# Slot table by one-hot products, and the first expert prepared during the shared expert's down products

## The edit

The slot table is no longer scattered to DRAM. For every four assignments of each token, VectorE makes two one-hot arrays (slot within a tile, number of the tile), ScalarE and GpSimd scale the second by the gate's high part, by the token and by the gate's low part, and TensorE sums the products in PSUM bank 7. These are 16 jobs "tb" of four products each, two behind each of seven shared products and two behind the first down pair. The gates of one row tile are now made at the "tb" job. Each row tile's store has a semaphore of its own and is issued by ScalarE's queue; expert 0's weights are split and its rows gathered between down products; expert 1's weights are loaded after the last "tb". The two buffers of split weights change places.

```diff
-        gu_parts = [over(f"gate_up_parts{b}", A, 8192) for b, A in enumerate((A_HG, A_O))]
+        gu_parts = [over(f"gate_up_parts{b}", A, 8192) for b, A in enumerate((A_O, A_HG))]
...
+        iota_f = part(A_W + 3584, P)
+        hot_row = [part(0, 4, P, of=m) for m in row_one_hot]
+        hot_tile = [part(A_QK + 7168 + 512 * r, 4, P) for r in range(2)]
+        hot_val = [part(0, 4, 3, P, of=m) for m in one_hot_values]
...
+            else:
+                job("tb", 2 * n - 2)
+                job("tb", 2 * n - 1)
         for t in range(TT):
             for half in range(2):
                 job("sd", t, half)
+            if t == 0:
+                job("tb", 2 * TT - 2)
+                job("tb", 2 * TT - 1)
 
         def emptier(j):
...
+                if b:
+                    wait_filled(sp, "tb", 2 * TT - 1)
                 load_gate_up(b, b)
                 load_down(b, b)
-            for t in range(TT):
-                sp.wait_ge(acc_half, 2 * t + 2)
-                sp.dma_start(out[P * t:P * t + P, :], x2[:, t, :]).then_inc(acc_out, 16)
             for b in range(2):
...
+                elif kind == "tb":
+                    u = j[1]
+                    pe.wait_ge(hot_ready, u + 1)
+                    pe.wait_ge(hot_gate, u + 1)
+                    pe.wait_ge(hot_pool, u + 1)
+                    for q in range(4):
+                        last = mm(ps[7][:, 0:3 * P], hot_row[u % 2][:, q, :],
+                                  hot_val[u % 2][:, q, :, :].rearrange("p v i -> p (v i)"),
+                                  u == 0 and q == 0, u == 2 * TT - 1 and q == 3, True)
...
+                elif kind == "tb":
+                    u = j[1]
+                    act.wait_ge(hot_ready, u + 1)
+                    act.wait_ge(gates_ready, 2 * (u // 2) + 2)
+                    for q in range(4):
+                        s = 4 * u + q
+                        ins = A(hot_val[u % 2][:, q, 1, :], hot_tile[u % 2][:, q, :], ACT.Identity,
+                                scale=gate_hi[:, s:s + 1].bitcast(F32))
+                    ins.then_inc(hot_gate, 1)
+                elif kind == "sd" and j[2]:
+                    t = j[1]
+                    act.wait_ge(acc_half, 2 * t + 2)
+                    act.dma_start(out[P * t:P * t + P, :], x2[:, t, :]).then_inc(acc_out[t], 16)
+                    if t == 2:
+                        wait_filled(act, "su", 1, 1)
+                        weights_hi(0, 0, False)
+                    if t == 4:
+                        act.wait_ge(tab_ready, 3)
+                        for b in range(2):
+                            gather_index(b, b, False)
                 elif kind == "sg":
                     _, f, half = j
                     A(a_sh[:, f, BANK * half:BANK * half + BANK], pb[:, :], ACT.Silu).then_inc(act_evac, 1)
 
...
-            act.wait_ge(acc_out, 16 * (TT + 1))
-            weights_hi(0, 0, False)
+            act.wait_ge(acc_out[2], 16)
+            move_xT(0, 0)
+            gather_index(2, 0)
             weights_hi(1, 1, False)
             down_hi(0, 0, False)
-            act.wait_ge(tab_in, 16)
-            for b in range(2):
-                gather_index(b, b, False)
-            move_xT(0, 0)
-            gather_index(2, 0)
+            act.wait_ge(acc_out[4], 16)
             silu(0, 0, False)
+            act.wait_ge(acc_out[3], 16)
             move_xT(1, 1)
             gather_index(3, 1)
+            act.wait_ge(acc_out[5], 16)
...
+            def gates_of_slots(t):
 
                 wide = [P, TOPK, NE]
-                for t in range(TT):
-                    mine = s8[:, TOPK * t:TOPK * t + TOPK]
-                    if t >= 2:
-                        dve.wait_ge(pay_ready, t - 1)
-                    step(V(eqb[:, t % 2], bc(r_sl[:, t:t + 1, :], wide), bc(mine.unsqueeze(2), wide), ALU.is_equal))
-                    step(V(eqb[:, t % 2], eqb[:, t % 2], bc(r_gate[:, t:t + 1, :], wide), ALU.mult))
-                    dve.tensor_reduce(pay[:, TOPK * t:TOPK * t + TOPK, 1], eqb[:, t % 2], AX, ALU.add
-                                      ).then_inc(pay_ready, 1)
+                at = slice(TOPK * t, TOPK * t + TOPK)
+                step(V(eqb[:, 0], bc(r_sl[:, t:t + 1, :], wide), bc(s8[:, at].unsqueeze(2), wide), ALU.is_equal))
+                step(V(eqb[:, 0], eqb[:, 0], bc(r_gate[:, t:t + 1, :], wide), ALU.mult))
+                step(dve.tensor_reduce(gate8[:, at], eqb[:, 0], AX, ALU.add))
+                dve.tensor_copy(gate_hi[:, at], gate8[:, at]).then_inc(gates_ready, 1)
+                dve.wait_ge(gates_ready, 2 * t + 1)
+                V(gate_lo[:, at], gate8[:, at], gate_hi[:, at].bitcast(F32), ALU.subtract).then_inc(gates_ready, 1)
+
+            def one_hots(u):
+
+                wide = [P, 4, P]
+                at = slice(4 * u, 4 * u + 4)
+                if u == 0:
+                    dve.wait_ge(iota_ready, 1)
+                if u >= 2:
+                    wait_filled(dve, "tb", u - 2)
+                iota = bc(iota_f.unsqueeze(1), wide)
+                V(hot_row[u % 2], iota, bc(row_f[:, at].unsqueeze(2), wide), ALU.is_equal)
+                V(hot_tile[u % 2], iota, bc(tile_f[:, at].unsqueeze(2), wide), ALU.is_equal).then_inc(hot_ready, 1)
+
+            def slot_table():
+
+                wait_filled(dve, "tb", 2 * TT - 1)
+                dve.tensor_scalar(tab[:, :, 0], ps[7][:, 0:P], float(T), None, ALU.add).then_inc(tab_ready, 1)
+                dve.tensor_copy(tab[:, :, 1], ps[7][:, P:2 * P]).then_inc(tab_ready, 1)
+                dve.wait_ge(tab_ready, 2)
+                V(tab[:, :, 1], tab[:, :, 1], ps[7][:, 2 * P:3 * P], ALU.add).then_inc(tab_ready, 1)
...
+                elif kind == "tb":
+                    u = j[1]
+                    if u % 2 == 0:
+                        gates_of_slots(u // 2)
+                    one_hots(u)
+                    if u == 2 * TT - 1:
+                        slot_table()
...
+                    if half and t in (3, 4):
+                        dve.wait_ge(acc_out[t - 3], 16)
+                        dve.memset(xg[t - 3], 0.0).then_inc(xg_zero, 1)
+                    if half and t in (5, 6):
+                        weights_lo_half(0, 0, t - 5)
...
-            dve.wait_ge(acc_out, 16 * (TT + 1))
-            for b in range(2):
-                dve.memset(xg[b], 0.0).then_inc(xg_zero, 1)
-            weights_lo(0, 0)
+            rows_lo(0, 0)
             weights_lo(1, 1)
-            dve.wait_ge(tab_in, 16)
-            rows_lo(0, 0)
+            dve.wait_ge(acc_out[4], 16)
             product(0, 0, False)
             rows_lo(1, 1)
...
-            pool.wait_ge(pad_out, 16)
-            for s in range(TT * TOPK):
-                if s % TOPK == 0:
-                    pool.wait_ge(pay_ready, s // TOPK + 1)
-                pool.indirect_dma_start(out=tab_d, out_offset=bass.IndirectOffsetOnAxis(ap=rowi[:, s:s + 1], axis=0),
-                                        in_=pay[:, s, :], in_offset=None).then_inc(scat_out, 16)
-            pool.wait_ge(scat_out, 16 * TT * TOPK)
-            pool.dma_start(tab, tab_d.rearrange("(p i) c -> p i c", p=P)).then_inc(tab_in, 16)
-            pool.wait_ge(acc_out, 16 * (TT + 1))
-            pool.wait_ge(xg_zero, 2)
+            pool.iota(iota_f, pattern=[[1, P]], base=0, channel_multiplier=0,
+                      allow_small_or_imprecise_dtypes=True).then_inc(iota_ready, 1)
+            for u in range(2 * TT):
+                pool.wait_ge(hot_ready, u + 1)
+                pool.tensor_scalar(hot_val[u % 2][:, :, 0, :], hot_tile[u % 2], tokid[:, u // 2:u // 2 + 1], None,
+                                   ALU.mult)
+                pool.wait_ge(gates_ready, 2 * (u // 2) + 2)
+                for q in range(4):
+                    s = 4 * u + q
+                    ins = pool.tensor_scalar(hot_val[u % 2][:, q, 2, :], hot_tile[u % 2][:, q, :],
+                                             gate_lo[:, s:s + 1], None, ALU.mult)
+                ins.then_inc(hot_pool, 1)
...
+                else:
+                    pool.wait_ge(xg_zero, i + 1)
                 gather(i, i % 2)
             down_low_pool(0, 0, False, False)
+            pool.wait_ge(zero_out, 16)
+            for t in range(TT):
+                pool.wait_ge(acc_out[t], 16)
```

More of the change, by code:

```diff
@@ L100, in build_program @@
         triangles = over("triangles", A_W + 2048, 2 * P)
+        gate_high = over("gate_high", A_HG + 9216 + 3 * NE, NE)
+        row_one_hot = [over(f"row_one_hot{r}", A_QK + 6144 + 512 * r, 512) for r in range(2)]
+        one_hot_values = [over(f"one_hot_values{r}", A_VI + 1536 * r, 1536) for r in range(2)]
         tokw_high = {"i": over("tok_w_high_i", A_HG, 4096), "v": over("tok_w_high_v", A_HG + 8192, 4096)}
@@ L206, in build_program @@
         r_gate = sqx[:, :].rearrange("p (t e) -> p t e", e=NE)
-        padtab = sqx[:, 0:2 * P].rearrange("p (i c) -> p i c", c=2)
```

(99 more changed lines are left out.)

## The computation

```python
idx = top_k(where(expert_mask, choice, -inf), 8)[1]          # (1024, 8)
gates = sel / sum(sel, axis=1) * 2.5
slot_tok = full((n_slots,), T).at[dest].set(flat_tok[order])  # token of each slot
slot_w = zeros((n_slots,)).at[dest].set(flat_w[order])        # its gate
def expert_block(acc, inp):
    tok, w, e = inp
    rows = h_pad[tok]
    y = swiglu(rows, w_gate[e], w_up[e], w_down[e])
    return acc.at[tok].add(y * w[:, None]), None
ffn = swiglu(h2, w_s_gate, w_s_up, w_s_down) + routed_experts(h2, ...)
x = x + gate2 * ffn
```

## Baseline

| what | value |
| --- | --- |
| median of 3 runs | 2465.03 us (2460.69 to 2472.77) |
| the profiled execution's own time | 2461.97 us |
| its span in the profile | 2460.0 us |
| TensorE (PE) busy | 2268.0 us, 92% |
| VectorE (DVE) busy | 1764.7 us, 72% |
| ScalarE (ACT) busy | 1339.8 us, 54% |
| GpSimd (POOL) busy | 994.4 us, 40% |
| share of TensorE in the chain that ended last | 72% |
| indirect stores to the slot table in that chain | 3% |

### One profiled run, no edit

How to read it: one execution, slowest core, us unless ns; L and a number is a source line. 1 busy time by engine, 2 the same in 40 slices (tenths; PEclk the granted TensorE clock), 3 DMA queues, 4 the chain that set the end, 5 groups by cost and what they waited for, 6 DMA issues and landing times.

```text
span 2460.0 us, 34908 instructions
## 1 busy us (share of the span) xinstructions
PE 2268.0 (92%) x10428; PEld 1733.6 (70%) x10428; DVE 1764.7 (72%) x1956; ACT 1339.8 (54%) x1718; POOL 994.4 (40%) x614
## 2 busy tenths in 40 slices
PE   2899999788899998999499999999999999999997
PEld 2687777544466665774278788888888888888886
DVE  7314666688532334474589999999999999999997
ACT  4213534588510112220167777777777777787875
POOL 1000000277410000115646655665666655555554
PEclk9899999899999999989799999999999999999999
DMA  7021011000223334122367777798887544543343
GB/s 276 18 69 35 26 44 52 14 1 1 93 79 106 103 94 159 52 95 104 116 253 230 245 219 218 237 319 299 268 250 237 177 124 131 190 123 89 97 148 111
DMA packets 138797, 338.18 MB, mean 137 GB/s; under 512 B 30257, under 2 KB 77361, under 8 KB 115953
## 3 DMA queue, kind: packets, MB, share of 16 engines
q1 hardware_dynamic: 99872, 269.82, 30.6%
q0 software_dynamic: 38864, 67.55, 12.4%
HBM read 542.04 MB, written 77.79 MB: 252 GB/s over the span
## 4 chain that ended last, share of the span: by engine, by line
PE 72%; DVE 8%; issue 6%; ACT 6%; POOL 4%; DMA 4%; SPq 0%; DVEq 0%; POOLq 0%; ACTq 0%
PE ps L645 67%; PE ps L856 4%; ACT tmp L931 3%; POOL slot_table L1883 3%; DMA gate_up<-in_w_e_up 2%; DMA region<-in_w_ada 1%; ACT region L931 1%; PE ps L874 1%; DVE tmp L1282 1%; DVE gate_up_parts L1744 1%; DVE rows_low L1738 1%; DVE gate_parts L1532 1%; DMA region<-in_w_out 0%; DVE down_low L1725 0%; POOL keep_low L1843 0%
## 5 line engine op out<-in xcount | busy, mean ns | idle before, releaser
L645 PE MATMUL ps<-gate_up_parts,rows_high 128*128 128x512 f32 x2032 | 643.6, 398 | 15.0 <-DVE rows_low L1738 15.0
L1744 DVE TENSOR_TENSOR gate_up_parts<-gate_up,gate_up_parts 128x2048 fp32r<-128x2048 f32 x256 | 576.9, 2294 | 3.8 <-ACT gate_up_parts L1158 3.8
L1158 ACT CAST gate_up_parts<-gate_up 128x2048 fp32r<-128x2048 f32 x256 | 476.2, 1911 | 47.2 <-DMA out_rows<-region 39.0
L645 PEld LDWEIGHTS ps<-gate_up_parts,rows_high 128*128 128x128 f32 x2032 | 375.7, 190 | 91.3 <-issue 13.7
L645 PE MATMUL ps<-gate_up_parts,rows_low 128*128 128x512 f32 x1016 | 400.5, 394 | 0.0
L645 PE MATMUL ps<-region 128*128 128x512 f32 (+10 forms) x1392 | 354.6, 467 | 33.0 <-ACT region L931 14.6
L1907 POOL DMA_INDIRECT out_rows<-region,tmp x127 | 277.6, 2185 | 201.2 <-issue 84.5
L1918 POOL TENSOR_TENSOR down_low<-region,down_high 128x1024 fp32r<-128x1024 f32 x127 | 308.2, 2427 | 7.1 <-issue 3.1
L645 PEld LDWEIGHTS ps<-region 128*128 128x128 f32 (+3 forms) x1392 | 149.2, 169 | 206.1 <-issue 153.6
L1896 POOL DMA_INDIRECT region<-h_rows,tmp x128 | 137.3, 1072 | 304.9 <-PE ps L856 258.0
L1173 ACT CAST down_high<-region 128x1024 fp32r<-128x1024 f32 x254 | 253.3, 1047 | 1.0 <-DMA region<-in_w_e_down 1.0
(11 more groups left out here) (279 smaller groups left out, 3874.7 us busy)
## 6 DMA issues: line engine op xcount, KB each, us to landing
gate_up<-in_w_e_gate SPq DMA_DIRECT2D x128, 1024.0 KB
gate_up<-in_w_e_up SPq DMA_DIRECT2D x128, 1024.0 KB
region<-in_w_e_down SPq DMA_DIRECT2D x127, 1024.0 KB
region<-in_w_in SPq DMA_DIRECT2D x36, 512.0 KB, 4.2
region<-in_w_ada SPq DMA_DIRECT2D x64, 256.0 KB, 2.7
region<-in_w_ada SPq DMA_DIRECT2D x4, 2048.0 KB, 16.1
region<-in_x SPq DMA_DIRECT2D x16, 512.0 KB, 13.6
out_rows<-region SPq DMA_DIRECT2D x9, 512.0 KB, 2.6
```

The costliest lines, as they stand in the source:

```text
L645: return pe.matmul(o, l, r, start=start, stop=stop, skip_group_check=skip)
L1158: act.copy(gu_hi[b][:, :, ks, :], e_gu[b][:, :, ks, :]).then_inc(w_hi, 1)
L1744: dve.tensor_tensor(gu_lo[b][:, :, ks, :], e_gu[b][:, :, ks, :], gu_hi[b][:, :, ks, :].bitcast(F32), ALU.subtract).then_inc(w_lo, 1)
```

## Timing with the edit

The kernel now needs 2.9% more time.

The changed kernel took 2535.55 us (median of 4 runs, 2532.09 to 2545.33) against 2464.82 us before (4 runs): a ratio of 1.0289 with a 95% interval of 1.0251 to 1.0328. It is slower by 71 us, twice the 35 us forecast and outside the range. The profiled execution is the slowest of the four: its span is 2543.6 us, so its parts are read against one another and against the stretch they stand in, not against the median.

What follows compares the result with a forecast made beforehand. The prediction took TensorE to bound the kernel: 19 us of added products, 40 us of waits and 8 us of lost clock, less 32 us won back, made +35 us and 2499 us, with a range of 2476 to 2514 us.

Steps and rivals of the forecast that it cites:

- TensorE stands about 8 us behind each of four "su" products and behind the first down pair, 40 us in all: TensorE's list: VectorE empties the bank, then makes gates and one-hots, GpSimd scales; five waits of 8 us, 40 us.
- GpSimd needs about 2.3 us for a set: GpSimd's scaling of one-hots: one 512-wide and four 128-wide operations, about 2.3 us, and 2.3 us more for the second set.
- Behind "sg" products the sets are ready in time: One-hot products behind the shared expert's "sg" products: the tables are ready in time, with no wait counted.
- The products cost 19 us: Added one-hot products in TensorE's order: sixty-four of 384 columns at about 0.3 us each, 19 us.
- The lower clock costs 8 us: TensorE after each stall: idling loses clock, 1.5 us added per stall, 8 us in all.
- The removed indirect stores and the moved preparation give 32 us back: Between the shared expert's down products and the first expert: transposes, a copy and the low part take 4 us instead of 36.
- The strongest way to the other side: Shared products: GpSimd and VectorE run far enough ahead that only 19 us of products are added; 32 us removed win, 2452 us.

## Looking back

### Why the prediction was wrong

The direction was right and the size was half of what was measured, 35 us forecast and 71 us measured. The main cause of the measured outcome is that TensorE stood still for 68.5 us ahead of the one-hot products (those that build the slot table) in its own list. With VectorE's table work moved ahead of emptying the shared product's bank, those waits fell to 26.7 us and the kernel from 2535.6 to 2489.0 us; with GpSimd's low-part operations left out as well (so that the gates lose their low part), to 14.0 us and 2472.6 us, level with the kernel before.

Point by point:

- *TensorE stands about 8 us behind each of four "su" products and behind the first down pair, 40 us in all.* This is the step that failed, by its size. The mechanism was as described: five long waits, each begun by VectorE emptying the bank first. They measured 12.7 us three times, then 11.6 and 12.4, together 62.1 us. ("su" and "sg" are the up and gate products of the shared expert.) That is 22 of the 34 us by which the stretch from the first "su" product behind the counts to the first expert's product grew beyond the forecast, 68.6 us against 35.
- *GpSimd needs about 2.3 us for a set.* That is the term inside it that was mis-sized. In the first three pairs it needed 5.1 us for the first set and 4.7 us for the second, in the last two 4.8 and 3.9 us. The estimate rested on 1.27 us for another 512-wide operation of GpSimd, which left 1.0 us for the four 128-wide ones; here the 512-wide scaling took 1.56 us, and 2.46 us beside VectorE's one-hots, and the four 128-wide operations took 2.3 to 3.1 us together: 0.6 to 0.8 us each on average, although each has a quarter of the elements. Without these four the pair of waits fell from 12.70 to 7.28 us.
- *Behind "sg" products the sets are ready in time.* VectorE's and GpSimd's parts were. ScalarE's was not: in its list the silu of the "sg" bank comes first, and its scaling of a set then cost TensorE 1.89 and 0.23 us each time, 6.4 us in all. The forecast had nothing for it.
- *The products cost 19 us.* They cost 20.3 us, but the agreement is luck. Ten of the sixteen sets ran at half clock, 1.62 us for four products, and six at full clock, 0.94 us. In the kernel with both edits, where most ran at full clock, all sixteen cost 15.0 us: the price of 0.3 us for a product was too high, and the lower clock made up for it.
- *The lower clock costs 8 us.* The shared products took 86.0 us instead of 77.4, that is 8.6 us more, of which some 2.7 stand in the first one and come before any of the new waits. So the waits cost about 6 us there, and some 6.8 us more in the one-hot products that ran at half clock (estimates from the rows): about 13 us for the lower clock, not 8. In one long wait the granted clock went from 1.00 to 0.72 and then to 0.50, at which the one-hot products ran.
- *The removed indirect stores and the moved preparation give 32 us back.* They gave 27.9: from the last shared product to the first expert's product it is 8.3 us instead of 36.2. The 4 us that are missing are a wait of 4.1 us for VectorE, which had two halves of weights (2.28 us each) and two clearings of row buffers (0.91 us each) among the last down products and so emptied their banks late; that is read from the timeline, and no run took these operations out.
- *The strongest way to the other side: GpSimd and VectorE run far enough ahead that only the products are added, 2452 us.* In the changed order of jobs they didn't. Even in the kernel with both edits, where they nearly do, the time was 2472.6 us: 14 us of waits at the first and last pair and at the "sg" products stay, 4.3 us of slower shared products, and only 27.7 us come back at the end. In the last pair, 5.3 us of wait stood behind ScalarE, whose list has the first row tile's store ahead of the scaling.

The table in DRAM with the rest of the change kept took 2462.3 us, 0.9984 of the kernel before: the preparation of the first expert without the faster table wins next to nothing, since TensorE still stood 28.55 us until the gathered rows came. So the loss comes with the one-hot jobs: they stand where TensorE had been busy without a pause, cost 97 us there (68.5 of waits, 20.3 of products, 8.6 of slower shared products), and give 28 of the 36 us back that TensorE had stood at the end.

### What to carry to other kernels

Work that is moved off an idle gap into the busy part of the limiting engine must be ready before that engine comes to it. In lists that all engines walk in the same order, look at what each helper does just before it: an engine that first empties the newest bank starts its own share only when the limiting engine has nothing left to do. Make the inputs of the next such job ahead of emptying the bank, as far as the buffers are free by then. Price small operations by their measured time for that size, not by their number of elements; whether another division of the scaling among the engines would have helped, no run here tested. And look at what stands ahead of a helper's share in its list, a store too: once the larger wait is gone, that is the next one.

### What the runs showed of the hardware

- GpSimd's operation with one 128x512 input and a scalar for each partition took 1.56 us, more than its two-input operation on 128x512 in the kernel before (1.27 us, mean of nine, with another output type). The tile view of the one-hot values after (instructions, then minimum, median and maximum in ns):

```profile
L955 ACT ACTIVATE one_hot_values<-region,gate_high x64: 384/388/402, 1139.0 to 1266.0; 128x128 fp32r<-128x128 f32 x64
L1958 POOL TENSOR_SCALAR one_hot_values<-region x64: 592/597/1382, 1141.5 to 1272.0; 128x128 fp32r<-128x128 f32 x64
...
L1953 POOL TENSOR_SCALAR one_hot_values<-region,tokid x16: 1554/1557/2465, 1139.0 to 1268.7; 128x512 fp32r<-128x512 f32 x16
```

- The same operation took 2.46 us when VectorE made one-hots beside it, and VectorE's own 128x512 operation in that time 1.10 us instead of 0.69. The Trainium skill, "SBUF — State Buffer", section "SBUF: two separate sides", says that the two engines share one pair of ports: of a VectorE operation with two SBUF inputs and a GpSimd operation that reads SBUF, the one that starts first has the pair to its end, and the other waits. The trace agrees as far as both grow longer together, and as far as the same GpSimd operation took 1.56 us each time that VectorE made no one-hots beside it; which of the two held the other up, it doesn't show.
- In the changed kernel the one-hot products behind waits of 9.4 to 10.1 us took 1.62 us for four each time, and 0.94 us behind the short waits at the "sg" products; the granted clock behind one of the long waits was 0.50.
